# Rotary half swap on ScalarE for two of five blocks, and VectorE's output remainder ahead of a weight half in late slots

## The diff under test

Two blocks, b = 2 and b = 4, are no longer rotated by TensorE. ScalarE copies the halves instead: `swap(b, n0, n)` does n of four copies, each of 32 partitions by two tiles by 256 tokens, from `qkv` into `rot_s`, all four for b = 2 in slot 2 ahead of `exps(0)`, and for b = 4 two in slot 5 behind `o_high(1)` and two in slot 6 between `exps(4)` and `o_high(2)`. GpSimd multiplies the result by sin ahead of its sum; VectorE no longer has that step for these two blocks. The sign moves from the table `rot` into the table `sin`. The waits for the counters `rot_done` and `rs_ready` are renumbered. Besides, in slots 7 to 12 VectorE runs `o_low(st-4)` ahead of the slot's first weight half, where the half was ahead of `o_low`; `logits(st-1)` still comes behind both.

```diff
@@ -105,6 +105,10 @@
+SWAPPED = (2, 4)
+SWAP_ROWS = [(0, 32), (32, 0), (64, 96), (96, 64)]
@@ -524,6 +529,11 @@
+                if b in SWAPPED:
+                    pool.wait_ge(swapped, 4 * SWAPPED.index(b) + 4)
+                    nc.gpsimd.tensor_tensor(rot_s[:, :, c0:L], rot_s[:, :, c0:L], spread(cst("sin"), 2, c0),
+                                            ALU.mult).then_inc(rs_ready, 1)
                 if b >= 2:
                     pool.wait_ge(rs_ready, b + 1)
                     pool.wait_ge(rc_ready, b + 1)
@@ -730,12 +740,22 @@
+                    def swap(b, n0, n):
+                        row = SW_Q + 2 * b - 2
+                        a.wait_ge(sw_drained, 2 * b + 1)
+                        a.wait_ge(roped, b)
+                        for dst, src in SWAP_ROWS[n0:n0 + n]:
+                            nc.scalar.copy(rot_s[dst:dst + 32, :, META:L],
+                                           qkv[src:src + 32, row:row + 2, META:L]).then_inc(swapped, 1)
...
                         if st == 2:
+                            swap(2, 0, 4)
                             exps(0)
@@ -756,8 +776,12 @@
                             exps(st - 2)
+                        if st == 6:
+                            swap(4, 2, 2)
                         if not early and 0 <= st - 4 < PAIRS:
                             o_high(st - 4)
+                        if st == 5:
+                            swap(4, 0, 2)
@@ -1071,8 +1095,8 @@
-                        v.wait_ge(rot_done, b + 1)
-                        if b >= 3:
+                        v.wait_ge(rot_done, min(b + 1, 3))
+                        if b >= 2:
                             v.wait_ge(roped, b)
@@ -1125,16 +1149,19 @@
-                        lo_halves(n0, 1)
+                        if st < SW_TILES + 1:
+                            lo_halves(n0, 1)
                         if st < SW_TILES:
                             drain_tile(st)
...
-                        elif st in (2, 4, 6):
-                            rope(st // 2 + 1)
+                        elif st == 4:
+                            rope(3)
                         if 0 <= st - 4 < PAIRS:
                             o_low(st - 4)
+                        if st >= SW_TILES + 1:
+                            lo_halves(n0, 1)
                         if 0 <= st - 1 < PAIRS:
                             logits(st - 1)
@@ -1552,7 +1579,7 @@
                         if b >= 2:
-                            pe.wait_ge(rs_ready, b)
+                            pe.wait_ge(rs_ready, 2)
@@ -1632,7 +1659,7 @@
-                            pe.wait_ge(rs_ready, 5)
+                            pe.wait_ge(rs_ready, 4)
@@ -1654,8 +1681,8 @@
-                        elif st in (2, 4, 6):
-                            rotate(st // 2 + 1)
+                        elif st == 4:
+                            rotate(3)
@@ -1797,11 +1824,11 @@
-    part("rot")[np.where(first, p + HD // 2, p - HD // 2), p] = np.where(first, -1, 1)
+    part("rot")[np.where(first, p + HD // 2, p - HD // 2), p] = 1
...
-    part("sin")[:] = np.sin(angle)
+    part("sin")[:] = np.where(first, -1, 1)[:, None] * np.sin(angle)
```

More of the change, by code:

```diff
@@ L420, in build @@
         rs_ready = sem("rs_ready")
+        swapped = sem("swapped")
         rc_ready = sem("rc_ready")
```

## What the kernel has to compute

```python
q, k, v = jnp.split(h @ w_in, [D_MODEL, D_MODEL + KV_DIM], axis=-1)   # 16 q heads, 4 kv heads of 64
q, k = rope(q, pos), rope(k, pos)
# rope: t1, t2 = first and second 32 of a head's 64
#   [t1 * cos - t2 * sin, t2 * cos + t1 * sin]
s = q k^T * 64 ** -0.5, masked; p = softmax([s_meta, s_band, sink]); o = p v
return o @ w_out
h = h + rms_norm(that)
```

## Baseline

| | |
|---|---|
| median of three executions | 1033.29 us |
| the profiled execution | 1033.83 us |
| its span, first to last instruction | 1032.0 us |
| mean granted TensorE clock | 0.998 of full speed |
| TensorE busy | 1020.8 us, 99% |
| VectorE busy | 653.0 us, 63% |
| ScalarE busy | 527.3 us, 51% |
| GpSimd busy | 16.8 us, 2% |

### Profiler output for the unedited kernel

How to read it: one execution, slowest core, us unless ns; L and a number is a source line. 1 busy time by engine, 2 the same in 40 slices (tenths; PEclk the granted TensorE clock), 3 DMA queues, 4 the chain that set the end, 5 groups by cost and what they waited for, 6 DMA issues and landing times.

```text
span 1032.0 us, 19401 instructions
## 1 busy us (share of the span) xinstructions
PE 1020.8 (99%) x7724; PEld 978.1 (95%) x7724; DVE 653.0 (63%) x915; ACT 527.3 (51%) x759; POOL 16.8 (2%) x28
## 2 busy tenths in 40 slices
PE   9999999999999999999999999999999999999997
PEld 8999999999998999999999999999998999888886
DVE  5765553478775876555348765554488777876632
ACT  5643443446665564444335543443447756655433
POOL 0000000000000000000000000000014000000000
PEclk9999999999999999999999999999999999999999
DMA  8665544514333256545551654544513244655451
GB/s 329 217 231 170 188 172 164 181 63 147 141 123 105 100 205 222 185 163 166 188 177 56 239 195 168 185 177 163 179 66 124 88 159 169 243 199 186 181 184 41
DMA packets 24533, 171.25 MB, mean 166 GB/s; under 512 B 2976, under 2 KB 2976, under 8 KB 4384
## 3 DMA queue, kind: packets, MB, share of 16 engines
q1 hardware_dynamic: 24048, 169.49, 46.3%
q10 hardware_dynamic: 432, 1.00, 0.2%
HBM read 169.43 MB, written 1.05 MB: 165 GB/s over the span
## 4 chain that ended last, share of the span: by engine, by line
PE 91%; DVE 4%; DMA 2%; ACT 2%; issue 1%; SPq 0%; DVEq 0%; ACTq 0%
PE ps L1277 21%; PE ps L1279 21%; PE ps L1278 21%; PE ps L1382 7%; PE ps L1380 3%; DMA raw<-in_panels_dram 2%; PE ps L1337 2%; PE ps L1339 2%; PE ps L1349 2%; PE ps L1679 2%; PE ps L1680 2%; PE ps L1678 2%; PE ps L1612 1%; PE ps L1584 1%; PE ps L1438 1%
## 5 line engine op out<-in xcount | busy, mean ns | idle before, releaser
L556 ACT CAST w_hi<-raw 128x1024 fp32r<-128x1024 f32 x312 | 312.6, 1048 | 349.5 <-PE ps L1279 260.2
L848 DVE TENSOR_TENSOR w_lo<-raw,w_hi 128x1024 fp32r<-128x1024 f32 x312 | 370.2, 1225 | 180.8 <-ACT w_hi L556 180.0
L1277 PE MATMUL ps<-y,w_lo 128*128 128x272 f32 (+1 forms) x1150 | 335.6, 292 | 0.3 <-DVE w_lo L848 0.2
L1279 PE MATMUL ps<-y,w_hi 128*128 128x272 f32 (+1 forms) x1150 | 332.2, 289 | 0.0
L1278 PE MATMUL ps<-y,w_hi 128*128 128x272 f32 (+1 forms) x1150 | 330.6, 287 | 0.0
L1277 PEld LDWEIGHTS ps<-y,w_lo 128*128 128x128 f32 x1150 | 216.4, 188 | 2.5 <-issue 1.1
L1278 PEld LDWEIGHTS ps<-y,w_hi 128*128 128x128 f32 x1150 | 216.8, 189 | 0.2
L1279 PEld LDWEIGHTS ps<-y,w_hi 128*128 128x128 f32 x1150 | 216.4, 188 | 0.0
L1277 PE MATMUL ps<-h_hi,w_lo 128*128 (+1 forms) x528 | 152.1, 288 | 0.0
L1278 PE MATMUL ps<-h_hi,w_hi 128*128 (+1 forms) x528 | 152.0, 288 | 0.0
L1279 PE MATMUL ps<-h_lo,w_hi 128*128 (+1 forms) x528 | 151.3, 286 | 0.0
(11 more groups left out here) (203 smaller groups left out, 1237.0 us busy)
## 6 DMA issues: line engine op xcount, KB each, us to landing
raw<-in_panels_dram SPq DMA_DIRECT2D x156, 1024.0 KB, 4.8
first<-in_first_dram SPq DMA_DIRECT2D x3, 784.0 KB, 6.9
xT<-in_x_dram SPq DMA_DIRECT2D x1, 1088.0 KB, 13.6
out_dram<-fT SPq DMA_DIRECT2D x4, 256.0 KB, 2.0
const<-in_const_dram ACTq DMA_DIRECT2D x1, 920.0 KB, 10.2
first<-in_first_dram SPq DMA_DIRECT2D x2, 392.0 KB, 3.7
gain_row<-in_row_dram SPq DMA_DIRECT2D x1, 512.0 KB, 5.7
gains<-in_gains_dram ACTq DMA_DIRECT2D x1, 48.0 KB, 3.6
```

Source lines behind the costliest of these rows:

```text
L556: nc.scalar.copy(w_hi[:, g % SLOTS, part], raw_part(g, part)).then_inc(hi_ready, 1)
L848: nc.vector.tensor_tensor(w_lo[:, g % SLOTS, part], raw_part(g, part), w_hi[:, g % SLOTS, part].bitcast(F32), ALU.subtract).then_inc(lo_re ...
L1277: nc.tensor.matmul(dst, w_lo[:, slot, pc], yh, start=first, stop=False, skip_group_check=shared)
L1279: return nc.tensor.matmul(dst, w_hi[:, slot, pc], yl, start=False, stop=last, skip_group_check=shared)
```

## Expected

TensorE, busy 99% of the span, was taken as the bound; -1.72 + 0.05 + 0.85 + 1.8 = +1.0 us took the profiled 1033.83 to 1034.8, a forecast median of 1034.3 us, own range 1033.6 to 1035.1, full range 1031.7 to 1035.9.

## On the chip

Change in run time: +0.17%.

| | before | after |
|---|---|---|
| median, 20 executions each | 1033.20 us | 1035.43 us |
| lowest, highest | 1032.84, 1038.13 | 1034.26, 1036.98 |
| span of the profiled execution | 1032.0 us | 1033.6 us |
| ratio after to before | | 1.0017, 95% interval 1.0011 to 1.0023 |

The account below looks back on a forecast made before the run.

Parts of the forecast that it names:

- the held-up sum of block 2: Rival: normalise(0) on VectorE keeps GpSimd from its sum, scores(2) waits 1.3 us more; +2.3 us, 1035.6 us; chance 0.12.
- The bound and the gain: The whole program is a queue of TensorE matmuls; removing two rotations gains 2 x 0.86 = 1.72 us.
- The copies: ScalarE's copies take 0.65 us each: 2.6 us for block 2, 1.3 us twice for block 4.
- The sum of block 2: Slot 2: GpSimd's sum ends at 786.05, scores(2) wants it at 786.08; slack nearly used up, 0.05 us booked.
- Block 4: Slots 5 and 6: GpSimd ends at 807.4, scores(6) comes at 807.5; no loss, hardly any slack.
- Slot 8: VectorE's new order makes TensorE wait 0.85 us at turn(6), 1.15 if already tied; gain left 0.8 us.
- Slots 10 and 11: Weight halves 11 and 13 run late and delay two panel loads; post norm 1.8 us worse by TensorE's time.
- the absorption that the prediction spoke of: A small wait in slot 7 would only be absorbed by TensorE's wait at turn(6).
- The clock: Rival: TensorE's clock halves behind pauses ahead of 841 us, time above 1038 us; chance 0.03, together with anything unseen.
- The sum: Rotations -1.72, slot 3 +0.05, slot 9 +0.85, post norm +1.8: +1.0 us against the profiled execution.

Follow-up runs that it names:

- e1: The change without its second part: copies kept, VectorE's weight half ahead of the remainder in all slots as before; 1033.42 us, ratio 1.000.
- e2: The kernel before with only the new VectorE order in slots 7 to 12, all rotations on TensorE; 1036.64 us, ratio 1.0031.
- e5: The change run again with no edit, for a second trace; 1035.64 us, ratio to before 1.0014.
- e6: The change with the old order in slot 8 alone, the weight half ahead of the remainder there; 1035.20 us, ratio to before 1.0014.
- e8: The change with the new order in slots 7 and 11 only; 1035.67 us, ratio 1.0017, against 1033.77 us of before beside it.
- e3: The change plus four unneeded matmuls into an unused bank, to keep TensorE busy in its post norm pauses; 1034.88 us, ratio to before 1.0011.

## Review

### Why the prediction held, point by point

The signs and the places were forecast, the sizes less well. The measured median is nearer to the 1035.6 us of a rival, the held-up sum of block 2, than to the forecast's 1034.3; that is chance, since the wait that this rival needs is not in the trace.

- **The bound and the gain.** Right. `scores(1)` starts 4.85 us behind S0 instead of 5.71, 0.86 us, for the first rotation, and `scores(5)` 26.23 us instead of 27.86, 1.63 us, for both less the 0.10 us of `scores(2)`. What moved the time besides were TensorE's waits and, in some executions, its clock.
- **The copies.** Right: 2.54 us for four, 0.62 us each, for 0.65. e1 shows that they are not what makes the change slow.
- **The sum of block 2.** Right in time (forecast 0.05 us of wait, measured 0.10), and the rival fell, but the port was contended: it was VectorE that stood. GpSimd had its sum from 783.88 to 785.19, and the four multiplications of `normalise(0)` beside it took 1.69 us instead of 0.97. TensorE did not wait for them. The timeline of after's VectorE:

```profile
784.07 0.18 DVE L1130 RECIPROCAL inv<-den 128x4 f32<-128x4 f32 x1
784.28 1.69 DVE L1135 TENSOR_SCALAR s<-s,inv 128x144 f32<-128x144 f32 x4
```

  By the Trainium skill, page "SBUF — State Buffer", section "Who interferes with whom", the one that starts first keeps the shared pair. The trace agrees: the first multiplication came 0.40 us behind GpSimd's start and took 1.01 us, where 0.28 is usual. Not every instruction stands, though: the reciprocal ahead of it took its usual 0.18 us beside the same sum.
- **Block 4.** Mis-sized. I had booked nothing and said that there was hardly any slack; slot 7 lost 0.46 us. Half of it is the same contention: the first instruction of `normalise(4)`, which takes 0.16 us elsewhere, took 0.69 beside GpSimd's second instruction. I had looked for this only at block 2:

```profile
805.45 1.28 POOL L540 TENSOR_TENSOR qkv<-rot_s,rot_c 128x512 f32<-128x512 f32 x1
```

```profile
806.06 0.69 DVE L1128 TENSOR_TENSOR den<-tot,snk 128x4 f32<-128x4 f32 x1
```

- **Slot 8.** Right. Measured from `o_high(3)` TensorE began `turn(6)` 816.95 - 806.68 = 10.27 us later, for 10.20 and a semaphore. Since slot 7 had lost 0.46 us already, only 0.50 us were lost here, the absorption that the prediction spoke of; e2, without the copies, shows the full price, a wait of 0.79 us and 0.99 us in all at `values(7)`, between the 0.85 booked and the 1.15 named for a chain that was tied already. The gain left at `values(7)` was 0.67 us, for 0.8.
- **Slots 10 and 11.** The mechanism is right, link by link, the size too small: 2.23 us instead of 1.8. The step that fell short is "the third panel lands at 829.3 + 4.98": both loads took longer, 5.07 us for the second panel (825.23 to 830.30) and 5.41 for the third (828.49 to 833.90).
- **The clock.** Given 0.03 with other unseen things, and it was there: 1.03 us in the first trace, nothing in the second. I had taken a pause of 0.57 us at full clock as the nearest row and the rest as unlikely. The size was wrong too: the prediction put this case above 1038 us, because it let all matmuls behind run at half clock for 5 us, while the low stretch lasted 3.4 us and swallowed the wait of 0.57 us ahead of the next sub-layer. As a term it belonged into the sum at about 1 us, with a chance that the runs do not give.
- **The sum.** Forecast -1.72 + 0.05 + 0.85 + 1.8 = +1.0. Traced: -1.72 + 0.10 + 0.46 + 0.50 = -0.66 at `values(7)`, +2.23 behind it, so +1.6 without the clock (64.30 - 62.71 in e5), +2.6 with it. The medians differ by 2.2 us, between the two. Slot 7's 0.46 us, which was not in the sum, was for the most part made up by the smaller loss at `turn(6)`, 0.50 for 0.85: two errors that cancel, and only so did the 0.8 at `values(7)` come out near.

### What to carry to other kernels

Where an engine's queue holds work that frees a buffer for a load, moving it behind a wait moves the load as well, and the bill comes two panels later, in a stage that has no slack; check each slot for which of the two operations comes from the later chain, and reorder only that slot (slot 7 here, which made a loss of 0.17% into a gain of 0.17%). A matmul taken off a full TensorE is worth its time only if the helpers' chains have slack at every meeting point: here 1.72 us became 1.2. An instruction of VectorE of the kinds that stood here (two inputs in SBUF, or the multiplication in place) that comes behind one of GpSimd is to be costed as starting when GpSimd ends, at each place where the two meet.

### What the runs showed of the hardware

- The granted clock fell to 1.2 GHz for some 3.4 us behind two pauses of TensorE of 1.54 and 0.43 us (after), and of 1.58 and 0.44 us (e6); it stayed at 2.4 GHz behind 1.64 and 0.44 us (e5), 1.82 and 0.44 us (e2) and 1.28 and 0.44 us (e8). The same program can have either (after and e5). It costs 1.0 to 1.1 us here, in the ones-matmuls. With four fillers (e3) the clock was up in the one trace, and no execution took over 1035.6 us, where the change's went up to 1036.98; that the fillers are the reason is likely, not shown.
- An addition of 128x4 elements with both inputs in SBUF took 0.69 us beside GpSimd for 0.16 alone: what an instruction of VectorE can lose is not bounded by its own size.
- A load of 1 MiB was usable 4.98 to 5.21 us after its release with none released in the 5 us before, and 5.41 to 5.69 us after it behind another one released 2.3 to 3.3 us before.
- ScalarE's copies with a shift over partitions don't overlap: four took 2.54 us at 0.62 us each, a step of 0.64, while casts of 1.05 us step by 0.95. Whether the shift is the reason, no run separates.
